# Layer one's opening: the order of norm, modulation weights and value blocks

## The diff under test

Both loaded tiles get their squares, sums, reciprocal and multiplication ahead of the modulation products; the first parameter load is cut so that only what these need comes first. After the modulation only tile 0 gets its affine pieces. The affine pieces of tile 1, the whole norm of tiles 2 to 4 and the preparation of the mixing's bias become entries of `chores`, of which each half of a value block pops four. Blocks 0 and 1 run in the order (0,0), (1,0), (0,1), (1,1); a block's layer-norm write is issued one half later; the mixing waits for its own tile's `vn.t` in place of all blocks; the two `lng` steps of the sample rows become chores too.

```diff
-    s.dma("sp", "par", par, par_d, writes=["par"])
+    PE_ = POFF["invc"][0]
+    s.dma("sp", "par", par[:, 0:PE_], par_d[:, 0:PE_], writes=["par"])
...
+    def first_affine(t):
+        x0, w = AG[t]
+        sg = segs(t) if t else [(-80, 432, 0)]
+
+        def last():
+            hdone[t] = True
+            if t + 2 < NT:
+                load_x(0, t + 2, *AG[t + 2])
+        return [lambda d=d: aff(0, t, d, x0, sg) for d in range(8)] + [last]
+
+    def first_norm(t):
+        x0, w = AG[t]
+        for d in range(8):
+            chores.append(lambda d=d: defer(1, sumsq(t, d, w)))
+        pause(4)
+
+        def root():
+            settle()
+            rstd(t, w)
+        chores.append(root)
+        pause(3)
+        A = [lambda d=d: xr(t, d, w) for d in range(8)]
+        B = first_affine(t)
+        chores.extend(A[0:4])
+        for i in range(4):
+            chores.extend([A[4 + i], B[i]])
+        chores.extend(B[4:])
+
     for t in range(2):
         load_x(0, t, *AG[t])
+    for t in range(2):
+        for d in range(8):
+            sumsq(t, d, AG[t][1])()
+        rstd(t, AG[t][1])
+        for d in range(8):
+            xr(t, d, AG[t][1])
     for i in range(4):
         ada_slots(0, list(range(4 * i, 4 * i + 4)))
-    for t in range(NT):
-        x0, w = AG[t]
-        for d in range(8):
-            sumsq(t, d, w)()
-        sg = segs(t) if t else [(-80, 432, 0)]
-        make_h(0, t, x0, w, sg)
-        if t + 2 < NT:
-            load_x(0, t + 2, *AG[t + 2])
+    s.dma("sp", "par", par[:, PE_:], par_d[:, PE_:], writes=["par"])
+    for f in first_affine(0):
+        f()
+    chores.extend(first_affine(1))
+    bias_q = []
+    for t in range(2, NT):
+        first_norm(t)
+        if t == 3:
+            chores.append(lambda: bias_q[0]())
...
+        def setup_bias():
+            bias_q.append(bias_loads)
...
+            chores.append(sums)
+            pause(2)
...
+        def v_half(blk, hf):
...
+            while not hdone[t]:
+                chores.pop(0)()
...
-                item(f, ["hT.%d" % t, "hS.%d" % t] + wvv[2 * hf][1] + wvv[2 * hf + 1][1], bk(p, p + 1))
+            item(f, ["hT.%d" % t, "hS.%d" % t] + wvv[2 * hf][1] + wvv[2 * hf + 1][1], bk(p, p + 1), 4)
...
+            while norms:
+                norms.pop(0)()
+            if hf == 0:
+                return
...
+                    for r in range(2):
+                        chores.append(lambda r=r: fetch(r))
+                        pause(20)
+                        chores.append(lambda r=r: affine(r))
...
+        for blk, hf in [(0, 0), (1, 0), (0, 1), (1, 1)] + [(blk, hf) for blk in range(2, 18) for hf in range(2)]:
+            v_half(blk, hf)
+        norms.pop(0)()
...
+                while ("S" if t == NT - 1 else "T") not in ready:
+                    chores.pop(0)()
...
-                item(f, ["vn.%d" % cc, "vns", "wsT"], bk(b))
+                item(f, ["vn.%d" % t, "wsT"] + (["vns"] if t == NT - 1 else []), bk(b))
```

More of the change, by code:

```diff
@@ L648, in build_program, with pause, settle, xr @@
     AG = [(-80, 512), (432, 384), (816, 384), (1200, 512), (1712, 416)]
+    hdone = [False] * NT
+    def pause(n):
+        for _ in range(n):
+            chores.append(lambda: None)
+    def settle():
+        while later:
+            later.pop(0)[1]()
+    def xr(t, d, w):
+        X = XT[t % 2][d]
+        s.op("dve", lambda h: h.tensor_tensor(out=X.v[:, 0:w], in0=X.v[:, 0:w], in1=RB.v[:, 0:w], op=ALU.mult), reads=[RB.key, X.key], writes=[X.key])
+    def aff(l, t, d, x0, sg):
+        X = XT[t % 2][d]
+        for (a, b, sq) in sg:
+            if sq == 0:
+                s.op("act", lambda h, a=a, b=b: h.activation(
+                    out=HT[:, d, 80 + a:80 + b], in_=X.v[:, a - x0:b - x0], func=AF.Identity, scale=gsv(l)[:, d, 0:1], bias=modv(l)[:, d, 0:1]),
+                    reads=[X.key, "gs%d" % l, "mod%d" % l], writes=["hT.%d" % t])
+            else:
+                s.op("dve", lambda h, a=a, b=b: h.tensor_scalar(
+                    out=HT[:, d, 80 + a:80 + b], in0=X.v[:, a - x0:b - x0], scalar1=gsv(l)[:, d, 1:2], scalar2=modv(l)[:, d, 1:2], op0=ALU.mult, op1=ALU.add),
+                    reads=[X.key, "gs%d" % l, "mod%d" % l], writes=["hS.%d" % t])
@@ L669, in layer_a @@
         lng_b = xsb("lng", 1024, 2048)
-        bs_b = xsb("bsb", 3072, 1024)
+        bs_b = xsb("bsb", 7168, 1024)
         biasT = v3(biasT_b.v, 16)
@@ L675, in layer_a, with bias_loads @@
         VN = [YS[:, cc, :] for cc in range(16)]
-        vnk = ["vn.%d" % cc for cc in range(16)]
-        def setup_bias():
+        def bias_loads():
             s.dma("pool", "wst", wsT_b.v, wst_d, writes=["wsT"])
@@ L681, in setup_bias @@
             s.dma("sp", "bsb", bs_b.v, bsa_d.partition_broadcast(128), writes=["bsb"])
[L682 to L690, removed]
-            for cc in range(16):
-                s.op("dve", lambda h, cc=cc: h.scalar_tensor_tensor(out=biasT[:, cc, :], in0=rs[:, cc // 2, :], scalar=pv_("lnab")[:, cc:cc + 1],
-                                                                    in1=bs[:, cc // 2, :], op0=ALU.mult, op1=ALU.add),
-                     reads=["par", "bsb"], writes=bk(p, p + 1) + ["biasT"])
@@ L695, in setup_bias @@
[L695 to L698, removed]
-            for cc in range(16):
-                s.op("dve", lambda h, cc=cc: h.scalar_tensor_tensor(out=biasS[:, cc, :], in0=rss[:, cc // 2, :], scalar=pv_("lnab")[:, cc:cc + 1],
-                                                                    in1=bs[:, cc // 2, 0:32], op0=ALU.mult, op1=ALU.add),
-                     reads=["par", "bsb"], writes=bk(b) + ["biasS"])
@@ L704, in layer_a, with sums, f @@
-        wvv = None
-        for blk in range(18):
+        def setup_bias():
+            bias_q.append(bias_loads)
+            def sums():
+                def f(h):
+                    ins = None
+                    for hf in range(2):
+                        ins = h.matmul(bank(6 + hf), lhsT=onesb, rhs=wsT[:, hf * 4:hf * 4 + 4, :], start=True, stop=True)
+                    return ins
+                s.op("pe", f, reads=["onesb", "wsT"], writes=bk(6, 7))
+            chores.append(sums)
+            pause(2)
+            rs = v3(PS[:, 3072:4096], 8)
+            for cc in range(16):
+                chores.append(lambda cc=cc: s.op("dve", lambda h: h.scalar_tensor_tensor(out=biasT[:, cc, :], in0=rs[:, cc // 2, :], scalar=pv_("lnab")[:, cc:cc + 1],
+                                                                                         in1=bs[:, cc // 2, :], op0=ALU.mult, op1=ALU.add),
+                                                 reads=["par", "bsb"], writes=bk(6, 7) + ["biasT"]))
+            chores.append(lambda: ready.append("T"))
+            chores.append(lambda: s.op("pe", lambda h: h.matmul(bank(6)[:, 0:256], lhsT=onesb[0:32, :], rhs=wsT[0:32, :, 0:32], start=True, stop=True),
+                                       reads=["onesb", "wsT"], writes=bk(6)))
+            pause(2)
+            rss = v3(bank(6)[:, 0:256], 8)
+            for cc in range(16):
+                chores.append(lambda cc=cc: s.op("dve", lambda h: h.scalar_tensor_tensor(out=biasS[:, cc, :], in0=rss[:, cc // 2, :], scalar=pv_("lnab")[:, cc:cc + 1],
+                                                                                         in1=bs[:, cc // 2, 0:32], op0=ALU.mult, op1=ALU.add),
+                                                 reads=["par", "bsb"], writes=bk(6) + ["biasS"]))
+            chores.append(lambda: ready.append("S"))
@@ L706, in layer_a @@
+        ready = []
+        norms = []
+        setup_bias()
+        wvv = [use(("wv", q)) for q in range(4)]
+        def v_half(blk, hf):
             n = 128 if blk < 17 else 32
@@ L708, in layer_a @@
             t = 0 if blk < 4 else 1 if blk < 7 else 2 if blk < 10 else 3 if blk < 14 else 4
-            if wvv is None:
-                wvv = [use(("wv", q)) for q in range(4)]
+            while not hdone[t]:
+                chores.pop(0)()
             gv = GV[blk % 2]
@@ L717, in layer_a, with f @@
             rs_ = stat[0:n, so + 27:so + 28]
[L718 to L727, removed]
-                item(f, ["hT.%d" % t, "hS.%d" % t] + wvv[2 * hf][1] + wvv[2 * hf + 1][1], bk(p, p + 1))
[L729 to L734, removed]
+            p = next_pair()
+            def f(h, p=p, hf=hf, c0=c0, n=n):
+                ins = None
+                for kc in range(8):
+                    for j in range(2):
+                        w = v3(wvv[2 * hf + j][0], 8)
+                        ins = h.matmul(bank(p + j)[0:n, :], lhsT=HT[:, kc, c0:c0 + n], rhs=w[:, kc, :], start=(kc == 0), stop=(kc == 7))
+                return ins
+            item(f, ["hT.%d" % t, "hS.%d" % t] + wvv[2 * hf][1] + wvv[2 * hf + 1][1], bk(p, p + 1), 4)
+            s.op("act", lambda h, p=p, hf=hf, gv=gv, n=n: h.activation(out=gv.v[0:n, hf * 1024:(hf + 1) * 1024], in_=PS[0:n, p * 512:p * 512 + 1024], func=AF.Gelu),
```

(37 more changed lines are left out.)

## The program it belongs to

```python
h = rms_norm(x, g_norm[i]) * (1.0 + scale) + shift      # shift, scale: from silu(c) @ w_ada[i]
u, v, z = split(h @ w_in_a, 3)
u = gelu(u)
v = layer_norm(gelu(v), ln_a_g, ln_a_b)                 # over 2048 columns
y = u * chunk_mlp_mix(v, w_s_a, b_s_a)                  # blocks of 128 positions, + bias
out = (y * silu(z)) @ w_out_a
x = x + gate * out
```

## Where the time went without the edit

| | |
|---|---|
| time, median of 3 runs | 2367.87 us (2365.78 to 2369.69) |
| profiled execution: its own time | 2366.21 us |
| span of the slowest core (5) | 2364.4 us (cores: 2350.3 to 2364.4) |
| TensorE busy in the span | 2123.2 us (90%) |
| VectorE busy | 1304.7 us (55%) |
| ScalarE busy | 715.5 us (30%) |
| GpSimd busy | 197.6 us (8%) |
| mean granted clock, core 5 | 0.968 |

### Profiler output for the unedited kernel

One profiled execution on the slowest core, in us unless ns is written; L12 is line 12 of the kernel. 1 busy time (PEld: TensorE's weight loads), 2 busy tenths in 40 slices (PEclk: granted clock), 3 DMA queues, 4 the chain that ended last, 5 costly groups with the idle time before them and its releaser, 6 DMA issues.

```text
span 2364.4 us, 38679 instructions; the slowest of 8 cores (2350.3 to 2364.4 us)
## 1 busy us (share of the span) xinstructions
PE 2123.2 (90%) x12651; PEld 1168.9 (49%) x12651; DVE 1304.7 (55%) x2565; ACT 715.5 (30%) x1237; POOL 197.6 (8%) x373
## 2 busy tenths in 40 slices
PE   1296799999989999999999899999788999999997
PEld 0042355555545555555554465556344544555553
DVE  1366566323466666666445454544674457776545
ACT  1631133333331111111243232223454443332121
POOL 2000210110011111110001100000000010000000
PEclk9598899999999999999999999999899999999999
DMA  9500362663452333332356644543466372022334
GB/s 188 137 14 5 47 101 33 127 105 84 141 108 46 57 57 56 58 57 43 109 161 136 122 83 92 112 84 81 121 147 185 123 159 38 2 46 46 90 97 140
DMA packets 145091, 215.04 MB, mean 91 GB/s; under 512 B 16800, under 2 KB 85408, under 8 KB 144160
## 3 DMA queue, kind: packets, MB, share of 16 engines
q0 software_dynamic: 50544, 96.00, 25.7%
q1 hardware_dynamic: 94352, 116.56, 16.1%
HBM read 255.07 MB, written 53.43 MB: 130 GB/s over the span
## 4 chain that ended last, share of the span: by engine, by line
PE 73%; DVE 10%; DMA 6%; issue 5%; ACT 4%; POOL 1%; DVEq 0%; ACTq 0%; SPq 0%; POOLq 0%
PE ps L468 50%; PE ps L611 16%; PE ps L935 3%; DVE big L527 2%; DVE big L733 2%; PE ps L521 2%; DMA big<-ybuf 2%; DMA big<-w_ada 2%; DVE big L531 1%; DMA ybuf<-big 1%; ACT big L534 1%; ACT big L729 1%; DMA big<-xt 1%; PE ps L949 1%; DVE big L1034 1%
## 5 line engine op out<-in xcount | busy, mean ns | idle before, releaser
L468 PE MATMUL ps<-big 128*128 128x384 bf16 (+4 forms) x7360 | 1362.7, 345 | 65.3 <-ACT big L1060 31.0
L468 PEld LDWEIGHTS ps<-big 128*128 128x128 bf16 x7360 | 715.5, 98 | 653.8 <-issue 91.1
L611 PE MATMUL ps<-big 128*128 128x384 bf16 (+4 forms) x2560 | 483.9, 343 | 0.7 <-ACT big L1060 0.7
L611 PEld LDWEIGHTS ps<-big 128*128 128x128 bf16 x2560 | 250.7, 98 | 206.4 <-issue 5.3
L635 DVE SCALAR_TENSOR_TENSOR big<-ps,big 128x384 f32<-128x384 f32 (+3 forms) x192 | 111.0, 581 | 217.1 <-PE ps L611 213.4
L520 ACT ACTIVATE big<-big 128x384 bf16<-128x384 f32 (+4 forms) x200 | 106.5, 552 | 315.1 <-DVE big L635 269.1
L534 ACT ACTIVATE big<-big 128x384 bf16<-128x384 f32 (+3 forms) x160 | 117.8, 736 | 111.3 <-DVE big L531 102.6
L975 DVE TENSOR_TENSOR big<-big,ps 128x384 bf16<-128x384 f32 (+1 forms) x96 | 50.3, 524 | 167.4 <-ACT big L971 155.7
L521 PE MATMUL ps<-big 128*128 128x384 bf16 (+4 forms) x200 | 72.6, 379 | 74.8 <-ACT big L520 74.5
L726 PE MATMUL ps<-big 128*128 128x512 bf16 (+1 forms) x576 | 128.3, 385 | 6.5 <-DVE big L692 2.5
L873 ACT ACTIVATE big<-ps 128x384 bf16<-128x384 f32 (+3 forms) x80 | 42.0, 525 | 283.0 <-PE ps L468 283.0
(11 more groups left out here) (112 smaller groups left out, 1563.5 us busy)
## 6 DMA issues: line engine op xcount, KB each, us to landing
big<-w_ada POOLq DMA_DIRECT2D x96, 256.0 KB, 5.9
big<-w_in_b POOLq DMA_DIRECT2D x64, 256.0 KB, 6.0
big<-w_in_c POOLq DMA_DIRECT2D x48, 256.0 KB, 5.5
big<-xbuf SPq DMA_DIRECT2D x56, 192.0 KB, 4.8
xbuf<-big SPq DMA_DIRECT2D x48, 192.0 KB, 3.2
gbuf<-big SPq DMA_DIRECT2D x16, 548.0 KB, 5.8
big<-gbuf SPq DMA_DIRECT2D x16, 548.0 KB, 4.8
ybuf<-big SPq DMA_DIRECT2D x16, 540.0 KB, 3.1
```

The lines of the kernel that those rows point to most:

```text
L468: ins = h.matmul(out, lhsT=lhs(k), rhs=rhs(k), start=(k == 0), stop=(k == n - 1))
L611: ins = h.matmul(bank(b)[:, 0:w], lhsT=w8[e // 8][:, e % 8, :], rhs=YS[:, e, x0:x0 + w], start=(i == 0), stop=(i == 15))
```

## Measured

The kernel now needs 2.8% less time.

| | before | after |
|---|---|---|
| time, median | 2368.78 us | 2301.18 us |
| ratio (95% interval) | | 0.9718 (0.9696 to 0.974) |
| profiled execution | 2366.21 us | 2300.88 us |
| span, slowest core | 2364.4 us | 2299.1 us |
| span, median of the 8 cores | 2361.2 us | 2296.7 us |

The last row is the cleanest measure of the opening: the z stage follows the u stage, and it begins on ScalarE with the load of the Silu table. These are that instruction on core 5 before and on core 5 after (start, duration in us).

The account below looks back on a forecast made before the run. TensorE mostly waits in the first 291 us; value blocks end at 205 us, with 5 us for VectorE's order and 6 us for weights u work begins near 216 us, 75 us earlier. TensorE-bound later stages keep this: 2293 us, range 2277 to 2312.

Parts of the forecast that it names:

- Tile 0 ready near 56 us, value weights landing between 53 and 75 us: Opening: affine pieces take 7.16 us behind the last modulation product at 46.33 us; four value-weight loads land about 53 to 75 us.
- Value blocks done at 205 us: Two halves early, 34 from about 75 us at 3.5 us each (120 us), plus at most 10 us of sum-of-squares products.
- Squares that wait for late tiles block the Gelus, about 2400 us: Strongest way to end slower: ScalarE's queue blocked, VectorE's chains serialised, value blocks 240 us instead of 130; slower given 0.03.
- VectorE's order costs 5 us, the weights of the u stage 6 us: Nearly full VectorE loses some 5 us in the value blocks; u-stage weights, their landing no longer hidden, add 6 us.
- 216 us instead of 291.2 us, 75 us less: Start of dense u work on TensorE: near 216 us after the change instead of 291.2 us, 75 us less.
- Later stages carry it through: Behind the opening, later stages bound by TensorE keep the 75 us gained, giving 2293 us.

Follow-up runs that it names:

- the changed kernel's second run: The changed kernel timed once more with no edit, against the kernel before: 2300.99 us, ratio 0.9724 (0.9709 to 0.9738).

## Afterwards

### Why the prediction was right

The kernel was forecast to go from 2367.87 to 2293 us (range 2277 to 2312) and took 2301.18 us, a ratio of 0.9718 (0.9696 to 0.974) to before. What the opening gains is read at the start of the z stage, which follows the u stage: 425.3 us before and 355.2 us after (medians of the eight cores), 70.0 us.

**The main cause.** The norms of tiles 2 to 4 (and the affine pieces of tile 1) now run between value products instead of ahead of them. Put back ahead of them, alone, they move the start of the z stage by 45.8 us and the time to 2345.19 us. The bias in pieces is worth 10.1 us at the z stage (4 us in the time), the tail (the sample rows' steps as chores, and the mixing waiting for its own tile only) 8.6 us, the early norms of tiles 0 and 1 0.2 us. All four undone cost 67.8 of the 70.0 us that the opening became shorter, and the time is that of before (ratio 1.0003, 0.9982 to 1.0023).

**Tile 0 ready near 56 us, value weights landing between 53 and 75 us: right.** The affine pieces of tile 0 ended just ahead of 56.67 us, and products waited for value weights until 59.37 and 73.56 us. The Trainium skill, "DMA: Bandwidth & Descriptors", section "Issuing engines are not separate DMA queues", says that transfers started by different engines run on the same 16 DMA engines and interleave. The trace agrees: tile 2 (1.5 MB), issued by SyncE while GpSimd's weights were in flight and followed by tile 3, took 27.28 us to land, and the larger tile 4 (1.66 MB), with no other load in flight, 9.2 us.

**Value blocks done at 205 us: 4 us short.** They were done at 209 us. The products took 131.6 us instead of the 127.0 us taken from before. Of this 1.3 us are products that the rows of before had left out; the rest goes with two spells at the 1.2 GHz level, 59.3 to 63 us and 73.5 to 76.5 us, each behind a stretch in which TensorE had waited for weights. TensorE also waited 4.7 us for squares (2.5 us of it for those of tile 2, whose transfer ended at 83.95 us) and 2.7 us for VectorE, which this sum had left at nothing. The sum-of-squares products took 6.5 us of the 10 us allowed for them.

**Squares that wait for late tiles block the Gelus, about 2400 us: seen, but small.** ScalarE stood 12.93 us for tile 2, with its squares ahead of the Gelus, until 84.03 us. TensorE lost 2.5 us by it. The value blocks took 150 us, from 59.37 to 209.03 us, and not 240 us.

**VectorE's order costs 5 us, the weights of the u stage 6 us: the sum was near, its split wrong.** At the start of the u stage TensorE idled 8.0 us (4.0 + 3.6 + 0.4), all of it for VectorE: the layer-norm writes of the sample rows stood ahead of the u stage's first modulation add in VectorE's queue, and later the sample rows' addition, whose operand took 8.59 us to land, stood there ahead of the u stage's own pieces. No product of the u stage waited for weights.

**The step that was mis-sized: "216 us instead of 291.2 us, 75 us less".** At 291.2 us the u stage of before was not beginning: from 275.60 to 280.43 us TensorE had already done the products below (timeline of before, core 5), and then waited 10.76 us for VectorE.

```profile
275.91 2.89 PE L468 MATMUL ps<-big 128*128 128x432 bf16 x8
...
278.80 1.46 PE L468 MATMUL ps<-big 128*128 128x384 bf16 x8
...
291.20 2.72 PE L468 MATMUL ps<-big 128*128 128x384 bf16 x8 [10.76 <-DVE big L494]
```

So the point to count from was 291.2 - 4.8 = 286.4 us. On the other side stand the u products' start at 209.4 us and 8.0 us of idling, 217.4 us: 69.0 us gained instead of 75 us. On the two cores that these numbers come from (core 5 before, core 1 after) the z stage begins 68.9 us earlier (426.40 to 357.53 us), in the median of the cores 70.0 us.

**Later stages carry it through: nearly.** Of 70.0 us at the z stage 64.5 us are left in the median core's span (2361.2 to 2296.7 us) and 66.9 us in the time (2367.87 to 2300.97 us, the medians behind the ratio). Most of what the span lost arises in the last layer, between about 1.6 and 1.77 ms of the changed kernel: the median core is 67.2 us ahead when it enters this stretch and 62.3 us when it leaves it. This is not fixed: in the profiled execution of the changed kernel's second run the median core's span was 2291.6 us, 69.6 us less than before. With tiles 0 and 1 normed behind the modulation again the kernel took 2296.63 us, 4 us less than the changed kernel's 2300.99 us, although the z stage begins at the same time. That it does not arise ahead of the z stage is shown; the cause is open. The two ran on different chips, but the kernel before took 2367.0 us beside the one and 2367.1 us beside the other.

### What to carry to other kernels

Norm the first tile, start the products, and feed the other tiles' norm pieces between them. Here it was worth 46 us. With the norms ahead the first value product came 63 us later; 17 us of that came back, since the blocks then took 133 us and not 150 us. VectorE and ScalarE must have room for the pieces (here they were busy for 105 and 76 of the 150 us). Moving work ahead of a wait gains nothing where a later transfer ends the same wait: here the first value product came 7.7 us earlier with tiles 0 and 1 normed first, and tile 2's landing at 84 us absorbed it. When a start time is read from "the first line of a dense stretch", look what of that stretch was already done ahead of the gap.

### What the runs showed of the hardware

The change put Sqrt and Gelu side by side on ScalarE. Each switch of tables cost 1.28 us, and the next instruction followed at once (a load at 158.41 us, the Sqrt at 159.70 us): three tiles' norms cost six loads, 7.7 us of an engine that was busy for 76 of these 150 us.

The first 32 value products took 8.9 us, with the granted clock at the 1.2 GHz level until 63 us; 32 products at the 2.4 GHz level take about 7.2 us. The level rose at 63 us, while they ran, and was low again when the next began at 73.56 us, behind 5.3 us without a product.

The mean granted clock of a core says little of its work. In the changed kernel it ran from 0.977 to 0.987, and the four cores at 0.977 and 0.978 differ from the rest mainly in the first 60 us, where they read 0.72 to 0.74 and the others 1.00 while TensorE was busy for 11 to 13 us on each of the eight. From 100 to 1605 us all eight read 0.98 to 1.00.
